# Dense attention: value products of two query tiles as three rounded passes of 256 columns

## The chip, the cores and the metric

One NeuronCore of a Trainium2 chip runs the whole program. The metric is device time in microseconds (us), the median of several executions. Names of engines: PE (TensorE), ACT (ScalarE), DVE (VectorE), POOL (GpSimd), SP (SyncE, which here only issues DMAs).

## The reference

Two transformer blocks run one after the other over 1024 tokens of width 1024; the second block adds 16 meta tokens in front and ends in an expert layer. The change touches only the dense grouped-query attention of the second block and the projection that reads its result:

```
qh = axial_rope(rms_norm_2(qb...)); kh = axial_rope(rms_norm_2(kb...))
# gqa_attention: 8 query heads in 2 groups of 4 that share one key and value head, head width 128
s = einsum('bqngd,bknd->bngqk', qb, k) * hd**-0.5      # 1040 x 1040 for each head
p = softmax(s, axis=-1)
ob = einsum('bngqk,bknd->bqngd', p, v)
yb = einsum('blf,fd->bld', ob, w_branch_b)
merged = sigmoid(ga) * ya + sigmoid(gb) * yb
h = h + einsum('bld,de->ble', merged, w_out)
```

All data is float32. A product on PE is written in one of two ways. An exact product takes float32 operands. A split product rounds each operand to a value PE takes in one pass (fp32r, "hi"), keeps what the rounding left over ("lo"), and adds three passes: hi x hi, hi x lo, lo x hi.

## The kernel before, in words

The dense attention works through the list `B_TILES` (L87): group g (0, 1), head j (0 to 3), query tile t (0 to 7, and a ninth tile of 64 rows with the meta queries of all four heads behind head 3). That makes NB = 66 tiles; a tile is a step of the loop, numbered s, and every engine runs the same loop with its own order written out by hand. Semaphores alone couple the engines.

On PE a step holds, in this order: `scores_b(s + 2)` (9 split passes of 348 columns into banks 0 to 2), on some steps the first half of a woven unit (`unit_b`, 12 passes of 348 columns of a projection, 24 in all), `turn_probs_b(s)` (9 transposes of the probabilities in `EB` into banks 3, 5 and 6), the unit's second half, and `values_b(s - 1)` (9 exact products of 128 columns into bank 7). At t = 3 of a head that has a successor, `query_sums` follows: 8 products of one column into bank 3. The table `B_UNITS` weaves 27 units: on t = 0, 1, 2 of heads 0 to 2 of both groups, and on t = 3 to 5 of head 2 and t = 0 to 5 of head 3 of group 0. So 39 steps have nothing woven in.

ACT copies the transposes to `PTb` (L2449, L2451), then takes the exponential of tile s + 2 (`exp_b`, L2391). At t = 4 it also takes the root for the next head's norm, and splits its queries (`q_hi`, L2382).

DVE does, in a step: `result_b(s - 2)` (bank 7 to `obT`, L2794), `scores_b(s + 2)` (banks 0 to 2 to `EB` with the row's extreme, L2779, after which PE may write banks 0 to 2 again), `divide(s + 1)` (L2786, L2788), and then what the next head needs: three products of the rotation for each woven query or key unit (L2714 to L2718), and at t = 4 the rest of its queries (`q_lo`, L2756), which waits for ACT's `q_hi`.

Behind the attention PE runs eight gate tiles (GB0 on, 24 x 3 passes each), then eight tiles of the second branch (BR0 on), which read `ob_hi` and `ob_lo`, then the output projection. Before the branch starts, ACT writes `ob_hi` from `obT` (L2482) behind its last gate, and DVE subtracts it to get `ob_lo` (L2856). In the gate stage SP loads weights and reads the first branch's product, `mergedT`, back from DRAM (`merged`, L2011). DVE multiplies gate and branch in `L2863` and adds them to `mergedT` in L2866.

Of the kernel before, what the change touches and what calls it, by code (L numbers as in the profile page):

```python
# [6 lines left out]
F32 = mybir.dt.float32  # L7
F32R = mybir.dt.float32r
# [101 lines left out]
B_UNITS = woven_units()  # L110
NORMED = [(GROUP - 2, 5), (GROUP - 1, 0), (GROUP - 1, 1)]
# [77 lines left out]
def build(nc, A, out):  # L189

    ctx = ExitStack()
    with ctx:
# [198 lines left out]
        ob_hi = at("ob_hi", [P, HEADS, TP], uT_at, F32R)  # L391
# [3 lines left out]
        m_lo = at("m_lo", [P, KD, TP], yT_at, F32R)  # L395
        assert ob_end + whole <= yT_at
# [34 lines left out]
        router_wide = at("router_wide", [P, KD, RW], uT_at + 12288)  # L431
        groups = at("groups_sb", [P, NE], uT_at + 16384)
# [27 lines left out]
        def thirds(t):  # L460
# [4 lines left out]
        hid_keep = nc.dram_tensor("hid_keep", (P, NF, T1), F32, kind="Internal").ap()  # L465
        m_keep = nc.dram_tensor("m_keep", (P, KD, TP), F32, kind="Internal").ap()
# [1496 lines left out]
        with nc.Block() as block:  # L1963

            @block.sync
            def _(sp):
# [43 lines left out]
                def merged(c):  # L2010
                    sp.dma_start(mergedT[:, bass.ds(c, 1), :], m_keep[:, bass.ds(c, 1), :]).then_inc(S["m_ld"], 16)  # L2011

                pairs(GB0 + 4, BR0 + 2, merged)
                for c in range(KD - 2, KD):
                    merged(c)
# [162 lines left out]
            def _(act):  # L2178
# [214 lines left out]

                def keep(d, j):
# [39 lines left out]
                act.wait_ge(S["bb_z"], 4)  # L2434
# [1210 lines left out]
```

## Time and profile before

| | us |
|---|---|
| median of 3 runs (3306.51 to 3309.46) | 3307.69 |
| profiled execution, whole | 3307.93 |
| its span in the trace | 3306.1 |
| PE busy / DVE busy / ACT busy in the span | 3206.6 / 1625.8 / 1121.4 |
| dense attention in the trace, first transposes to first gate product | 2144.8 to 2561.9 |
| eight gate tiles | 2561.9 to 2654 |

The profiled execution is 1.8 us longer than its span, and 0.24 us above the median. Times below are on the span's axis. In the trace every exact product shows as two PE instructions. A matmul's recorded duration includes its way through the array, so successive ones overlap in the record; the pitch (start to start) is what one costs in a row of them.

### The profile page before, as it was taken

The numbers are of one execution on the slowest core, as the hardware profiler recorded it, in microseconds if no ns is written. First come the engines' busy times: TensorE is split into PE (matmuls) and PEld (weight loads), VectorE is DVE, ScalarE is ACT, GpSimd is POOL, SyncE is SP. The second block draws the span as 40 slices with busy tenths as digits, with TensorE's granted clock in tenths as the row PEclk, the third lists the DMA queues.
The fourth block names the chain that finished last, engine by engine and source line by source line (L and its number), as shares of the span: only waits on it lengthen the run. The fifth ranks groups of instructions, "written<-read, shape, count | busy, mean of one in ns | idle before, by whom it ended". The sixth has DMA issues, their size and how long they took to land.

```text
span 3306.1 us, 52336 instructions
## 1 busy us (share of the span) xinstructions
PE 3206.6 (97%) x20620; PEld 2859.4 (86%) x20620; DVE 1625.8 (49%) x2700; ACT 1121.4 (34%) x2097; POOL 993.9 (30%) x688
## 2 busy tenths in 40 slices
PE   8999999999999999999999999999999999799997
PEld 6677768788888888999999899999999999799997
DVE  5554556755554545666666633155455043522223
ACT  3433333333322213555555531155455110300002
POOL 3112224787773333222222132200100222122222
PEclk9999999999999999999999999999999999799998
DMA  4000012122224112000000012100000221478888
GB/s 159 26 33 33 33 64 102 64 77 77 77 91 197 50 45 97 20 20 21 26 20 20 14 46 84 65 27 28 25 22 20 90 90 51 180 249 314 309 312 292
DMA packets 80582, 294.98 MB, mean 89 GB/s; under 512 B 11298, under 2 KB 16226, under 8 KB 77200
## 3 DMA queue, kind: packets, MB, share of 16 engines
q1 hardware_dynamic: 67296, 243.92, 20.3%
q0 software_dynamic: 6160, 18.63, 2.3%
q10 hardware_dynamic: 6944, 29.90, 2.3%
q8 instruction: 127, 2.08, 0.3%
q14 instruction: 55, 0.45, 0.0%
HBM read 239.39 MB, written 47.70 MB: 87 GB/s over the span
## 4 chain that ended last, share of the span: by engine, by line
PE 56%; DVE 2%; ACT 1%; issue 1%; DMA 0%; POOL 0%; SPq 0%; POOLq 0%; ACTq 0%; DVEq 0%
PE PS L657 14%; PE PS L3083 7%; PE PS L3536 7%; PE PS L645 5%; PE PS L3147 4%; PE PS L3566 4%; PE PS L3299 4%; PE PS L3114 3%; PE PS L3368 3%; PE PS L3333 3%; PE PS L3148 0%; PE PS L3096 0%; PE PS L3314 0%; PE PS L3369 0%; DVE affT L2936 0%
## 5 line engine op out<-in xcount | busy, mean ns | idle before, releaser
L679 POOL CAST w_hi<-ring 128x1024 fp32r<-128x1024 f32 x130 | 135.4, 1042 | 1563.5 <-PE PS L657 406.4
L681 POOL TENSOR_TENSOR w_lo<-ring,w_hi 128x1024 fp32r<-128x1024 f32 x130 | 332.6, 2558 | 10.4
L2214 ACT ACTIVATE EA<-EA,small_sb 128x1040 f32<-128x1040 f32 x144 | 166.6, 1157 | 186.3 <-DVE small_sb L2632 186.3
L2632 DVE CUSTOM_DVE_ANT_0 EA<-PS,biasH,low_a 128x1024 f32<-128x1024 f32 x128 | 163.6, 1278 | 57.8 <-PE PS L3114 57.8
L3083 PE MATMUL PS<-u_hi,w_hi 128*128 128x348 f32 x504 | 173.5, 344 | 0.0
L3083 PE MATMUL PS<-u_lo,w_hi 128*128 128x348 f32 x504 | 162.1, 322 | 0.0
L3083 PE MATMUL PS<-u_hi,w_lo 128*128 128x348 f32 x504 | 161.8, 321 | 0.0
L1610 DVE TENSOR_TENSOR hid_lo<-hid,hid_hi 128x1024 fp32r<-128x1024 f32 x44 | 91.9, 2128 | 118.7 <-ACT hid_hi L1252 118.7
L1702 PE MATMUL PS<-u_hi,w_hi 128*128 128x512 f32 x352 | 147.2, 418 | 3.0 <-POOL w_lo L681 2.3
L1899 PE MATMUL PS<-t_hi,slot_hi 128*128 128x512 f32 x352 | 138.7, 394 | 5.6 <-DVE t_lo L1511 4.0
L3147 PE MATMUL PS<-Va,PTa 128*128 128x128 f32 (+1 forms) x1152 | 139.9, 275 | 0.0
L1702 PE MATMUL PS<-u_lo,w_hi 128*128 128x512 f32 x352 | 139.3, 396 | 0.0
L1899 PE MATMUL PS<-t_hi,slot_lo 128*128 128x512 f32 x352 | 138.5, 394 | 0.0
L1702 PE MATMUL PS<-u_hi,w_lo 128*128 128x512 f32 x352 | 138.5, 394 | 0.0
L1899 PE MATMUL PS<-t_lo,slot_hi 128*128 128x512 f32 x352 | 138.1, 392 | 0.0
L3147 PEld LDWEIGHTS PS<-Va,PTa 128*128 128x128 f32 (+1 forms) x1152 | 133.7, 181 | 3.1 <-issue 1.7
L3368 PE MATMUL PS<-PTb,Vb 128*128 128x128 f32 (+1 forms) x1056 | 129.4, 276 | 5.5 <-DVE obT L2794 5.5
L2779 DVE CUSTOM_DVE_ANT_0 EB<-PS,zero_sb,rq 128x1044 f32<-128x1044 f32 (+1 forms) x66 | 86.1, 1304 | 91.7 <-PE PS L3333 48.4
L3368 PEld LDWEIGHTS PS<-PTb,Vb 128*128 128x128 f32 x1056 | 124.5, 192 | 6.8 <-issue 6.7
L657 PE MATMUL PS<-u_hi,w_hi 128*128 128x348 f32 (+1 forms) x528 | 124.0, 338 | 4.7 <-POOL u_lo L608 1.9
L2648 DVE SCALAR_TENSOR_TENSOR EA<-EA,small_sb,EA 128x1040 f32<-128x1040 f32 (+1 forms) x72 | 127.0, 1764 | 2.6
L3536 PE MATMUL PS<-xsT,w_gate_sb 128*128 128x130 f32 x1024 | 125.1, 275 | 0.9 <-DVE xsT L2973 0.9
(489 smaller groups left out, 8323.8 us busy)
## 6 DMA issues: line engine op xcount, KB each, us to landing
ring<-in_stream SPq DMA_DIRECT2D x130, 512.0 KB, 3.3
w_gate_sb<-in_w_gate SPq DMA_DIRECT2D x64, 512.0 KB, 7.3
w_up_sb<-in_w_up SPq DMA_DIRECT2D x64, 512.0 KB, 7.3
w_down_sb<-in_w_down SPq DMA_DIRECT2D x64, 512.0 KB, 5.8
gu_raw<-in_gate_up SPq DMA_DIRECT2D x22, 1024.0 KB, 5.4
hid_keep<-hid_out SPq DMA_DIRECT2D x17, 512.0 KB, 2.9
hid<-hid_keep ACTq DMA_DIRECT2D x15, 512.0 KB, 16.2
x_keep<-xT ACTq DMA_DIRECT2D x1, 4176.0 KB, 14.7
```

The costliest lines, as they stand in the source:

```text
L645: return nc.tensor.transpose(out, in_, eye[0:k, 0:k])
L657: last = mm(bank(to_bank, width), w[j][:, c, :], src[:, c, b * width:(b + 1) * width], start=(c == 0 and k == 0), stop=(c == KD - 1 and k ...
L679: pool.tensor_copy(w_hi[j][:, :, :], w_raw[j][:, :, :]).then_inc(S["w_rounded"], 1)
L681: pool.tensor_tensor(w_lo[j][:, :, :], w_raw[j][:, :, :], w_hi[j][:, :, :], ALU.subtract).then_inc(S["w_split"], 1)
L1702: last = mm(bank(2 + half), w[n % 2][:, d, :], src[:, d, half * BANK:(half + 1) * BANK], start=(d == 0 and k == 0), stop=(d == KD - 1 and ...
L1899: last = mm(product_bank(i, s), slots[s][w][:, c, :], operands[s][src][:, c, :], start=(c == 0 and k == 0), stop=(c == HALF - 1 and k == 2))
L2214: act.activation(e[0:m, :], e[0:m, :], ACT.Exp, scale=-1.0, bias=small[0:m, 8 + 2 * par + k:9 + 2 * par + k], accum_out=small[0:m, 12 + 2 ...
L2632: dve.tensor_tensor_reduce(e[0:m, 0:T1], wide(2 * k, T1, m), bias, -1.0, low_a[0:m, t, k:k + 1], ALU.add, ALU.min, low).then_inc(S["aa_max ...
L3083: last = mm(bank(WEAVE, CH), w[slot][:, d, :], src[:, d, columns_of(c)], start=(d == 0 and k == 0), stop=(d == KD - 1 and k == 2))
L3147: mm(bank(7, P, 0, m), PTa[par][:, j, 0:m], Va[:, j, :], start=(j == 0), stop=False)
L3368: mm(bank(7, m), Vb[:, i, :], PTb[s % 2][:, i, 0:m], start=(i == 0), stop=False)
L3536: last = mm(bank(b + 2 * (j % 2), CAP), w[:, j, c, :], xsT[:, c, :], start=(c == 0), stop=(c == KD - 1))
```

## The change

- Tiles are taken in pairs of even and odd t (`VALUE_GROUPS`: 32 pairs, and the two 64-row tiles alone, 34 groups). Both tiles' transposed probabilities lie beside each other, so one product has 256 columns. A group's products stand behind the transposes of the tile that follows it: on t = 2, 4, 6 and on t = 0 of the next head.
- The value product becomes a split product: 27 passes of 256 columns for a pair where two tiles had 18 exact products. The values are split once for each group g (`Vb_hi`, `Vb_lo`, at `value_step(g)`).
- ACT copies a tile's transposes in three pieces to `PT_hi`, rounding them; DVE subtracts each piece from the same bank into `PT_lo` (`lower_probs`, behind `divide`), and PE may write a bank again only after that (`bb_pl` in place of `bb_pt`, also in `query_sums`).
- The result in bank 7 goes to `ob_oh` by ACT and, less that, to `ob_ol` by DVE, and both are stored to DRAM by two DMAs that ACT issues. `obT` and its split ahead of the second branch are gone: SP loads `ob_hi` and `ob_lo` back in the gate stage (16 loads in place of 8), PE waits for all of them ahead of the branch, and ACT then issues the 8 loads of `mergedT`.

```
+VALUE_GROUPS = []
+for s, (_, _, t) in enumerate(B_TILES):
+    if t % 2:
+        VALUE_GROUPS[-1] += (s,)
+    else:
+        VALUE_GROUPS.append((s,))
+VALUED = {steps[-1] + 1: n for n, steps in enumerate(VALUE_GROUPS)}
+RESULT = {steps[-1] + 2: n for n, steps in enumerate(VALUE_GROUPS)}
+STORE = {steps[-1] + 3: n for n, steps in enumerate(VALUE_GROUPS)}
...
SP
-                sp.wait_ge(S["bb_ob"], NB)
-                sp.wait_ge(S["m_st"], 16 * KD)
+                sp.wait_ge(S["m_st"], 16 * KD + 32 * NG)
+                def results(c):
+                    for part, kept in zip((ob_hi, ob_lo), ob_keep):
+                        sp.dma_start(part[:, bass.ds(c, 1), 0:T2].bitcast(F32), kept[:, bass.ds(c, 1), :]).then_inc(S["m_ld"], 16)
...
ACT
+                    if s in STORE:
+                        act.wait_ge(S["bb_ob"], n + 1)
...
+                                act.dma_start(kept[:, GROUP * g + j, t * P:(t + 2) * P], done).then_inc(S["m_st"], 16)
...
+                    if s in RESULT:
+                        act.wait_ge(S["bb_o"], n + 1)
+                        if len(VALUE_GROUPS[n]) == 2:
+                            act.wait_ge(S["m_st"], 16 * KD + 32 * n)
+                        act.activation(ob_oh[:, kept_columns(n)], bank(7, cols.stop), ACT.Copy).then_inc(S["bb_oh"], 1)
...
+                    for i in range(2):
+                        act.wait_ge(S["bb_t"], 3 * s + 2 + i)
+                        act.activation(probs[:, 4 * i:4 * i + 4, cols], bank(5 + i)..., ACT.Copy).then_inc(S["bb_pt"], 1)
...
-                for c in range(HEADS):
-                    act.activation(ob_hi[:, c, :], obT[:, c, :], ACT.Copy).then_inc(S["br_hi"], 1)
+                act.wait_ge(S["m_ld"], 32 * HEADS)
+                for c in range(KD):
+                    act.dma_start(mergedT[:, c, :], m_keep[:, c, :]).then_inc(S["m_ld"], 16)
...
DVE
+                def lower_probs(s):
+                    dve.wait_ge(S["bb_pt"], 3 * s + 1)
+                    dve.tensor_tensor(lo[0:META, NT, cols], bank(3, m, P, META), hi[0:META, NT, cols], ALU.subtract).then_inc(S["bb_pl"], 1)
+                    for i in range(2):
+                        dve.wait_ge(S["bb_pt"], 3 * s + 2 + i)
+                        dve.tensor_tensor(lo[:, tiles, cols], bank(5 + i)..., hi[:, tiles, cols], ALU.subtract).then_inc(S["bb_pl"], 1)
...
PE, turn_probs_b
                     if s:
-                        pe.wait_ge(S["bb_pt"], 2 * s - 1)
+                        pe.wait_ge(S["bb_pl"], 3 * s - 2)
...
+                    for b in range(2):
+                        if s:
+                            pe.wait_ge(S["bb_pl"], 3 * s - 1 + b)
...
PE, value_chunks
+                        for k, (v, probs) in enumerate(((v_hi, hi), (v_hi, lo), (v_lo, hi))):
+                            last = mm(bank(7, cols.stop), v, probs[:, i, cols], start=(i == 0 and k == 0), stop=(i == NT and k == 2))
...
PE, ahead of the second branch
+                pe.wait_ge(S["m_ld"], 32 * HEADS)
...
-                                      None if j else lambda c: pe.wait_ge(S["br_lo"], c + 1))
+                                      None)
```

PE in the dense attention, a step with nothing woven in (group 0, head 0, t = 5), before. L3333 is `scores_b` of tile s + 2, L645 `turn_probs_b`, L3368 and L3369 `values_b`; every such step reads alike:

```order
L3333 MATMUL PS<-k_hi,q_hi 128x348 x3
L3333 MATMUL PS<-k_lo,q_hi 128x348 x3
L3333 MATMUL PS<-k_hi,q_lo 128x348 x3
L645 MATMUL PS<-eye_sb,EB_213 16x128
L645 MATMUL PS<-eye_sb,EB_213 128x128 x8
L3368 MATMUL PS<-PTb_219,Vb 128x128 x8
L3369 MATMUL PS<-PTb_219,Vb_meta_217 128x128
```

PE at the same place after the change, t = 5 and the beginning of t = 6 (L3410 is `scores_b`, L659 the transposes, L3452 `value_chunks`):

```order
L3410 MATMUL PS<-k_lo,q_hi 128x348 x3
L3410 MATMUL PS<-k_hi,q_lo 128x348 x3
L659 MATMUL PS<-eye_sb,EB_214 16x128
L659 MATMUL PS<-eye_sb,EB_214 128x128 x8
L3410 MATMUL PS<-k_hi,q_hi 128x348 x3
L3410 MATMUL PS<-k_lo,q_hi 128x348 x3
L3410 MATMUL PS<-k_hi,q_lo 128x348 x3
L659 MATMUL PS<-eye_sb,EB_212 16x128
L659 MATMUL PS<-eye_sb,EB_212 128x128 x8
L3452 MATMUL PS<-PT_hi_221,Vb_hi 128x256
L3452 MATMUL PS<-PT_lo_223,Vb_hi 128x256
L3452 MATMUL PS<-PT_hi_221,Vb_lo 128x256
```

The step t = 5 has lost its products, and t = 6 has 27 passes behind its transposes, of which the first ones are shown.

DVE at t = 5 of the same head, before: the result, the scores (L2779), the division:

```order
L2794 COPY obT<-PS 128x128
L2779 ISA EB_212,small_sb<-PS,zero_sb,rq_237 128x1044
L2779 ISA small_sb 128x1
L2786 RECIPROCAL small_sb<-small_sb 128x1
L2788 TENSOR_SCALAR EB_211<-EB_211,small_sb 128x1040
```

and after (L2871 is `result_b`, on odd t only; L2835 the scores; L2852 and L2856 `lower_probs`):

```order
L2871 TENSOR_TENSOR ob_ol<-PS,ob_oh 128x256
L2835 ISA EB_213,small_sb<-PS,zero_sb,rq_241 128x1044
L2835 ISA small_sb 128x1
L2842 RECIPROCAL small_sb<-small_sb 128x1
L2844 TENSOR_SCALAR EB_212<-EB_212,small_sb 128x1040
L2852 TENSOR_TENSOR PT_lo_223<-PS,PT_hi_221 16x128
L2856 TENSOR_TENSOR PT_lo_223<-PS,PT_hi_221 128x4x128 x2
```

Three subtractions from PSUM have come in behind the division in every step, and the result's copy has become a subtraction of 256 columns in every second step.

PE at t = 3 of the same head, after, around the one-column products of `query_sums` (L3391):

```order
L3410 MATMUL PS<-k_hi,q_lo 128x348 x3
L659 MATMUL PS<-eye_sb,EB_212 16x128
L659 MATMUL PS<-eye_sb,EB_212 128x128 x8
L3391 MATMUL PS<-ones_sb,sq_b 128x1 x8
L3410 MATMUL PS<-k_hi,q_hi 128x348 x3
L3410 MATMUL PS<-k_lo,q_hi 128x348 x3
L3410 MATMUL PS<-k_hi,q_lo 128x348 x3
L659 MATMUL PS<-eye_sb,EB_213 16x128
```

No value products stand between the transposes and the sums any more; before, they did.

SP in the gate stage, the body of its loop, before:

```order
L672 ISA
L672 DMA ring_60<-in_stream 128x1024
L2011 ISA
L2011 DMA mergedT<-m_keep 128x1044
L672 ISA
L672 DMA ring_61<-in_stream 128x1024
L2011 ISA
L2011 DMA mergedT<-m_keep 128x1044
```

and after:

```order
L686 ISA
L686 DMA ring_60<-in_stream 128x1024
L2042 ISA
L2042 DMA ob_hi<-ob_keep_hi 128x1040
L2042 REGISTER_ALU
L2042 DMA ob_lo<-ob_keep_lo 128x1040
L686 ISA
L686 DMA ring_61<-in_stream 128x1024
```

Each pass of the loop issues two loads more.

## Rows read from the trace of the kernel before

**Rows 1.** Windows: length, busy (instructions) of PE, PEld, DVE, ACT, POOL, clock, DMA.
```profile
2200.00:2250.00 50.00, 48.95 (x379) 48.17 (x378) 25.24 (x55) 25.83 (x43) 3.43 (x2) 1.00 0.08 23
```

**Rows 2.** Timeline, a step with nothing woven in: start, us, engine, line.
```profile
2235.66 0.73 PE L3333 MATMUL PS<-k_hi,q_hi 128*128 128x348 f32 x3
2236.23 0.64 PE L3333 MATMUL PS<-k_lo,q_hi 128*128 128x348 f32 x3
...
2237.18 1.15 PE L645 MATMUL PS<-eye_sb,EB 128*16 128x128 f32 x9
...
2237.49 1.30 DVE L2779 CUSTOM_DVE_ANT_0 EB<-PS,zero_sb,rq 128x1044 f32<-128x1044 f32 x1 [1.26 <-PE PS L645]
2238.16 1.95 PE L3368 MATMUL PS<-PTb,Vb 128*128 128x128 f32 x16
2238.36 1.03 ACT L2451 ACTIVATE PTb<-PS 128x1024 f32<-128x1024 f32 x1 [0.61 <-PE PS L645]
...
2238.92 0.76 DVE L2788 TENSOR_SCALAR EB<-EB,small_sb 128x1040 f32<-128x1040 f32 x1
```

**Rows 3.** Timeline, PE: half a woven unit, and the 64-column products.
```profile
2150.02 0.32 PE L3299 MATMUL PS<-u_hi,w_hi 128*128 128x348 f32 x1
...
2151.78 0.32 PE L3299 MATMUL PS<-u_hi,w_lo 128*128 128x348 f32 x1
...
2559.94 1.97 PE L3368 MATMUL PS<-PTb,Vb 128*128 128x64 f32 x16 [0.47 <-DVE obT L2794]
```

**Rows 4.** DVE: a group by form, and two products of the rotation in the timeline.
```profile
L2794 DVE COPY obT<-PS 128x128 f32<-128x128 f32 x64 | 18.6, 290 | 89.2 <-PE PS L3369 89.2
...
2210.56 0.51 DVE L2714 TENSOR_TENSOR cos_part<-raw_b,cos_sb 128x348 f32<-128x348 f32 x1
...
2210.99 0.51 DVE L2716 TENSOR_TENSOR part_b<-part_b,sin_sb 128x348 f32<-128x348 f32 x1
```

**Rows 5.** Timeline, PE: value products and sums of group 0, head 0.
```profile
2163.04 1.95 PE L3368 MATMUL PS<-PTb,Vb 128*128 128x128 f32 x16
2167.47 1.95 PE L3368 MATMUL PS<-PTb,Vb 128*128 128x128 f32 x16
2169.48 1.84 PE L3314 MATMUL PS<-ones_sb,sq_b 128*128 128x1 f32 x16
2173.68 1.95 PE L3368 MATMUL PS<-PTb,Vb 128*128 128x128 f32 x16
2179.31 2.02 PE L3368 MATMUL PS<-PTb,Vb 128*128 128x128 f32 x16 [1.04 <-DVE obT L2794]
2183.81 1.95 PE L3368 MATMUL PS<-PTb,Vb 128*128 128x128 f32 x16
```

**Rows 6.** Windows and timeline around the last one-column sums (2500.00 to 2501.84).
```profile
2497.99 1.95 PE L3368 MATMUL PS<-PTb,Vb 128*128 128x128 f32 x16
2505.88 2.19 PE L3368 MATMUL PS<-PTb,Vb 128*128 128x128 f32 x16
...
2504.00:2506.00 2.00, 2.00 (x11) 2.00 (x10) 1.65 (x4) 0.27 (x1) 0.00 (x0) 0.50 0.00 0
```

**Rows 7.** Timeline and window, PE at the start of the second branch.
```profile
2658.70 1.21 PE L657 MATMUL PS<-ob_hi,w_hi 128*128 128x348 f32 x3 [4.89 <-DVE ob_lo L2856]
...
2663.19 0.74 PE L657 MATMUL PS<-ob_hi,w_lo 128*128 128x348 f32 x3
...
2658.60:2661.00 2.40, 2.29 (x8) 2.33 (x9) 2.40 (x3) 2.40 (x4) 0.00 (x0) 0.50 0.97 351
```

**Rows 8.** The end of the attention, timeline of PE.
```profile
2557.19 2.05 PE L3368 MATMUL PS<-PTb,Vb 128*128 128x128 f32 x16
...
2561.94 0.72 PE L657 MATMUL PS<-u_hi,w_hi 128*128 128x348 f32 x3
```

**Rows 9.** DMAs of mergedT and m_keep: issues (first, last start), time to landing.
```profile
L2011 SPq DMA_DIRECT2D mergedT<-m_keep x8: 347/348/1051, 2578.1 to 2636.3; - x8
...
DMA to landing us min/median/max: 2.6/3.9/6.6
```

More of the change, by code:

```diff
@@ L358, in build @@
         assert o.at <= tok_at
-        mergedT = at("mergedT", [P, KD, TP], yT_at)
+        mergedT = at("mergedT", [P, KD, TP], uT_at)
         o = Overlay(late_at, top)
-        obT = o.put("obT", [P, HEADS, TP])
-        ob_end = o.at
+        ob_end = late_at + whole
+        ob_oh, ob_ol = (o.put(n, [P, 2 * P + GROUP * META], F32R) for n in ("ob_oh", "ob_ol"))
         q_hi = o.put("q_hi", [P, T2], F32R)
@@ L389, in build @@
         sq_m, qm_f = o.put("sq_m", [P, GROUP * META]), o.put("qm_f", [P, GROUP * META])
[L391 removed]
+        ob_hi = at("ob_hi", [P, HEADS, TP], ob_end + whole, F32R)
         ob_lo = at("ob_lo", [P, HEADS, TP], late_at, F32R)
@@ L2005, in _ @@
                 pairs(GB0 + 2, GB0 + 4)
-                sp.wait_ge(S["bb_ob"], NB)
-                sp.wait_ge(S["m_st"], 16 * KD)
[L2010 to L2015, printed above, removed]
+                sp.wait_ge(S["m_st"], 16 * KD + 32 * NG)
+                def results(c):
+                    for part, kept in zip((ob_hi, ob_lo), ob_keep):
+                        sp.dma_start(part[:, bass.ds(c, 1), 0:T2].bitcast(F32), kept[:, bass.ds(c, 1), :]).then_inc(S["m_ld"], 16)
+                pairs(GB0 + 4, BR0 + 2, results)
+                for c in range(HEADS - 2, HEADS):
+                    results(c)
                 sp.wait_ge(S["w_used"], tile_done(BR0 - 1))
@@ L2469, in _ @@
                         split_queries(*after, 1)
[L2470 to L2473 removed]
+                    if s == value_step(g):
+                        act.wait_ge(S["ob_v"], 3 * g + 1)
+                        act.activation(Vbm_hi[0:META, :], bank(3, P, 2 * P, META), ACT.Copy).then_inc(S["ob_vs"], 1)
+                        for i in range(2):
+                            act.wait_ge(S["ob_v"], 3 * g + i + 2)
+                            act.activation(Vb_hi[:, 4 * i:4 * i + 4, :], bank(5 + i).rearrange("p (t n) -> p t n", n=P), ACT.Copy).then_inc(S["ob_vs"], 1)
+                for s in range(NB, max(STORE) + 1):
+                    result_b(s)
                 with act.Fori(0, KD // 2) as i:
@@ L2849, in _ @@
                         lower_keys(g + 1)
-                result_b(NB - 2)
-                result_b(NB - 1)
-                dve.memset(obT[:, :, T2:TP], 0.0).then_inc(S["pad_set"], 1)
-                for c in range(HEADS):
-                    dve.wait_ge(S["br_hi"], c + 1)
-                    dve.tensor_tensor(ob_lo[:, c, :], obT[:, c, :], ob_hi[:, c, :], ALU.subtract).then_inc(S["br_lo"], 1)
+                for s in range(NB, max(RESULT) + 1):
+                    if s in RESULT:
+                        result_b(s)
+                for part in (ob_hi, ob_lo):
+                    dve.memset(part[:, :, T2:TP].bitcast(F32), 0.0).then_inc(S["pad_set"], 1)
                 with dve.Fori(0, KD // 2) as i:
@@ L3347, in turn_probs_b @@
                     turn(bank(3, m, P, META), e[0:m, T1:T2], m).then_inc(S["bb_t"], 1)
-                    if s:
-                        pe.wait_ge(S["bb_pt"], 2 * s)
-                    if j == 0 and t < 2:
-                        pe.wait_ge(S["ob_vs"], 3 * g + (3 if t else 1))
-                    if B_UNITS.get((g, j, t - 2), (0, VALUES, 0))[1] == KEYS:
-                        pe.wait_ge(S["ob_ksd"], 3 * (g + 1) + t - 4)
-                    for i in range(NT):
-                        last = turn(bank(5 + i // 4, m, (i % 4) * P), e[0:m, i * P:(i + 1) * P], m)
```

170 lines of the change are left out of this document (106 added, 64 removed).

## The prediction

> **What bounds the kernel now.** Start with the windows. In 50 us of the dense attention PE is busy for 48.95, DVE for 25.24 and ACT for 25.83, at clock 1.00 [rows 1]: PE sets the pace, but the two engines that take the new work are already half full. Next the timeline of a step with nothing woven in. PE does scores, transposes and exact value products, and the next step's products start 4.43 us after this one's (2163.04 and 2167.47) [rows 5]. DVE's score pass waits for PE, not PE for DVE [rows 2]. Then the exceptions. Once a head PE stands 1.04 us because DVE is late with a result [rows 5], and at the start of the second branch it stands 4.89 us for `ob_lo` and then runs at clock 0.50 [rows 7]. What the change is worth must be read from these places, step by step.
>
> **Prices.** Exact products: 16 recorded in 1.95 us, the last one's own 0.275 taken off, is a pitch of 0.112; 18 make a tile, 2.01 us, so 4.02 for two. The 64-column ones have the same pitch, (1.97 - 0.28) / 15 = 0.113 [rows 3]: below 128 columns something other than columns sets it. A pass of 348 columns costs (2151.78 - 2150.02) / 11 = 0.160 [rows 3], of which 348 columns at 2.4 GHz (clock 1.00) are 0.145. No row shows a rounded pass of 256 columns. From below it cannot beat the 0.112 just seen for 128 columns twice over; from above it is at most the 0.160 of a longer pass. I take 256 / 2.4 = 0.107 plus the same 0.014 that 348 columns leave over, 0.120, since it is the same kind of instruction. A pair then costs 27 x 0.120 = 3.24 instead of 4.02.
> The Trainium skill, page "TensorE: Matmul & The Clock Gate", section "Back-to-back issue gap", gives columns / 2.4 plus 2.5 ns, which is 109 ns at 256 columns, but 147 at 348, where the row has 160. By the page the pair would cost 2.95 and the 32 pairs 9 us less than in my sum; the row is why I don't take it.
>
> Other terms. Scores: 9 x 0.158 = 1.42 (2236.23 to 2237.18 holds six of them and shows 0.158; the first group starts 0.1 early behind the exact product). Transposes 0.98 (2237.18 to 2238.16). The score pass of DVE starts 0.31 after PE's next instruction, lasts 1.30, and the division starts 1.43 after it [rows 2]. Half a unit: 12 x 0.160 = 1.91. A DVE subtraction of 348 columns takes 0.51 and its successor starts 0.43 after it; the copy of 128 from PSUM takes 0.29 [rows 4]. The slope between them is 1.0 ns a column, so 512 columns take 0.69 and hold DVE for 0.61; the 16-row piece takes at most 0.29. A hand-over between engines I put at 0.15, an estimate from the 0.31 above less what PE needs to drain.
>
> **The ring that replaces PE's pace.** All DVE work that PE waits for now stands in one line. In two steps with nothing woven in, PE's own work falls from 8.86 to 3.24 + 2 x (1.42 + 0.98) = 8.04. But the order sets a longer path. Count from the start of a pair's products: 3.24, scores to 4.66, DVE's score pass 4.97, division 6.40, first small subtraction 7.08, the two large ones 7.29 and 7.90, ended 8.59, hand-over 8.74, the last four transposes 0.44, next products at 9.18. Scores of the tile after it fit in at 6.42 to 7.84. ACT is off this path: its copies end some 2 us after the transposes start, before the division does. So two such steps take 9.18 against 8.86: slower by 0.3, although PE has 0.8 less to do. Where units are woven in, PE's own 3.8 us more a step covers DVE.
>
> **The sum in the attention**, by stretches from one pair's products to the next:
> - t = 0 to 2, two units: 3.24 + 2 x 2.40 + 4 x 1.91 = 15.68 against 4 halves and two whole old steps, 16.5. Gain 0.8, seven times: +5.6.
> - t = 2 to 4 with the sums, nothing woven (five heads): before, 10.64 (2163.04 to 2173.68). Now the sums wait for the small subtraction of tile 3, ended at 7.37 by the ring, so they run 7.5 to 9.3; scores and transposes to 11.7. Loss 1.1, five times: -5.5. The two heads with units there gain 0.8 each: +1.6.
> - t = 4 to 6: before, 10.13 with the stall of 1.04 (2173.68 to 2183.81). After, DVE comes 0.1 later out of `q_lo`, and the result no longer holds up the products of t = 5, as there are none: 9.3. Gain 0.8 five times, and 1.2 for the two other heads: +5.2.
> - t = 6 to the next 0: the next scores wait for DVE till 6.42, then scores, half a unit, transposes, half a unit end at 12.6; before 12.7. Nothing.
> - The last head, nothing woven, four stretches at 0.3: -1.2. Its end: 3.24, a result that ACT and DVE must take off bank 7 (about 1.1), and 27 passes for the 64-row tile, 7.6 against 4.75 [rows 8]: -2.8. The first 64-row tile, 3.24 against 2.0: -1.2. The first step has no products any more: +2.0. Splitting the values twice goes ACT, DVE, PE through banks 3, 5 and 6 (0.6 more each): -1.2.
> Together +2.5 us gained.
>
> **The clock.** One-column sums load PE little. Of seven such stretches one is followed by clock 0.50, and its interval is 7.89 us instead of 6.21, 1.7 lost [rows 6]. After the change PE idles 1.8 us (5.7 to 7.5) ahead of 1.8 us of sums in five heads, a quiet stretch twice as long. I take three of the five as slowed, one of which replaces the one there is: 2 x 1.7 = 3.4 lost. Bounds: 5 x 1.7 less 1.7 lost, or 1.7 gained.
>
> **The second branch.** No copy and no subtraction stands ahead of it. PE gets back 4.89 us, and the slow clock after it: five groups of three passes from 2658.70 to 2663.19 take 4.49 instead of 5 x 0.48, 2.1 us [rows 7]. Together +7.0. Cover: the last loads. SP issues until 2636.3 now [rows 9] and the branch begins at 2653.8; with six loads of 0.52 MB where there were three, 3.1 MB must land in 17 us. At the 351 GB/s of the window in rows 7 that is 9 us. If the cover were gone each us late costs one.
> The stores of a pair are 128 KB each, and the next pair's result waits for them. ACT issues them one step ahead, some 4 us; a load or store of 522 KB lands in 2.6 at best [rows 9], so these should not hold it. ACT's `mergedT` loads start with the branch and are needed 12 us later by DVE (24 x 3 x 0.158); being late there by up to a further 10 us holds nobody, since PE only waits for the gate products. Casting the values, the memsets and ACT's issues lie beside PE's woven units.
>
> **Sum.** 2.5 - 3.4 + 7.0 = 6.1 us. 3307.93 (the profiled execution) - 6.1 = 3301.8, and that execution was 0.24 above the median: 3301.6.
>
> **Rivals.**
> 1. The ring doesn't bind (DVE's pieces or hand-overs are shorter, or PE's transposes start earlier than I count). Then PE's saving stands whole: 32 x 0.78 less 2 x 1.24 is 22.5, plus the stalls of 1.04 taken away, 5, plus 7: 35, so 3273. For it: DVE is half idle over the window. Against it: the path above is made of waits in series, which a mean doesn't see. Part of the way counts here too, 3273 to 3292. Chance 0.17.
> 2. The quiet stretches slow the clock every time, and DVE's pieces don't overlap (0.08 more each, three pieces, about 20 rings: 4.8). 3301.6 + 3.4 + 4.8 = 3310. By the Trainium skill, page "TensorE: Matmul & The Clock Gate", section "Part 1: The HAM clock gate", the half clock is the default and only activity lifts it; by that rule all five would be slowed, and the rows above agree once in seven. Chance 0.17.
> 3. Slower: the pass of 256 columns is dearer than counted. It stands in every ring, 864 passes. My gain of 6.1 is gone at a pitch of 0.120 + 6.1 / 864 = 0.127, and at 0.135 it is slower by over 0.2%. At 0.160, the price of 348 columns, it is 3301.6 + 35 = 3336. Against it: 0.112 is seen for two turns of 128. Chance 0.10.
> 4. The loads of `ob_hi` and `ob_lo` come late and PE stands as it did: the 7.0 are not gained, 3308.6. Chance 0.10.
> My forecast, 3295 to 3308, holds 0.46.
>
> **How the numbers follow.** 0.2% is 6.6 us, about what a measurement of this kernel can tell from no change: faster is under 3301.1, slower over 3314.3. My own case lies half and half about the first bound, 0.24 and 0.22. Rival 1 is faster, 0.17. Rival 2 is same 0.12, slower 0.05; rival 3 slower 0.08, same 0.02; rival 4 same 0.08, slower 0.02. Faster 0.42, same 0.43, slower 0.15. The range leaves out the deeper half of rival 1, most of rival 3 and an edge of rival 2: 3284 to 3316.
>
> **What would show it.** In the changed profile: the value passes at a pitch of 0.120; two steps with nothing woven at 9.2 us; PE idle before `scores_b` and the transposes in them, ended by DVE's score pass and `lower_probs`; the sums started some 1.8 us behind the transposes, and half clock behind some of them; no idle time ahead of the second branch, at clock 1.00. I am wrong if those steps take 8.1 (rival 1), if the pitch is over 0.127, or if PE waits for a DMA at the branch.

## The result, and the profile after

The changed kernel takes 3310.78 us (median of 20 runs, 3304.98 to 3315.37), the kernel before 3306.51 us in its 20 runs on the same chip (3301.56 to 3309.46). The ratio is 1.0014, 95% interval 1.0008 to 1.0021: a little slower, and clear of no change: inside the 0.2% that I had called "same", but the forecast of 3301.6 lay on the other side. The profiled execution has a span of 3313.0 against 3306.1.

Start with the value products, in the timeline of PE: the first two of the 27 passes of a pair and the last.

```profile
2160.66 0.28 PE L3452 MATMUL PS<-PT_hi,Vb_hi 128*128 128x256 f32 x1
2160.78 0.28 PE L3452 MATMUL PS<-PT_lo,Vb_hi 128*128 128x256 f32 x1
...
2163.78 0.28 PE L3452 MATMUL PS<-PT_hi,Vbm_lo 128*128 128x256 f32 x1
```

(2163.78 - 2160.66) / 26 = 0.120, the pitch of the sum. No row of before had this pass; [rows 3] had its two neighbours. Next two bare steps of the last head, PE in the timeline, from behind the products of one pair to the first product of the next (their neighbours before: [rows 2]).

```profile
2525.11 0.64 PE L3410 MATMUL PS<-k_hi,q_hi 128*128 128x348 f32 x3
2525.58 0.64 PE L3410 MATMUL PS<-k_lo,q_hi 128*128 128x348 f32 x3
2526.06 0.64 PE L3410 MATMUL PS<-k_hi,q_lo 128*128 128x348 f32 x3
2526.54 1.14 PE L659 MATMUL PS<-eye_sb,EB 128*16 128x128 f32 x9
2528.22 0.74 PE L3410 MATMUL PS<-k_hi,q_hi 128*128 128x348 f32 x3 [0.53 <-DVE small_sb L2835]
2528.80 0.64 PE L3410 MATMUL PS<-k_lo,q_hi 128*128 128x348 f32 x3
2529.27 0.64 PE L3410 MATMUL PS<-k_hi,q_lo 128*128 128x348 f32 x3
2529.74 1.39 PE L659 MATMUL PS<-eye_sb,EB 128*16 128x128 f32 x9
2530.89 0.37 PE L3452 MATMUL PS<-PT_hi,Vb_hi 128*128 128x256 f32 x1
```

The pair before it began at 2521.78, so the two steps take 9.11; forecast 9.18, before 8.86. PE stands 0.53 for DVE's score pass, and the second transposes take 1.15 instead of 0.98 (2529.74 to 2530.89), because their last four wait for `lower_probs`. The ring is there, of the length forecast.

Now the stretch that decides, the sums of group 0, head 0; its counterpart of before is [rows 5]. Timeline of PE and DVE.

```profile
2165.33 1.14 PE L659 MATMUL PS<-eye_sb,EB 128*16 128x128 f32 x9
...
2167.74 0.27 DVE L2852 TENSOR_TENSOR PT_lo<-PS,PT_hi 16x128 fp32r<-16x128 f32 x1
2167.94 1.27 DVE L2856 TENSOR_TENSOR PT_lo<-PS,PT_hi 128x512 fp32r<-128x512 f32 x2
...
2168.16 3.17 PE L3391 MATMUL PS<-ones_sb,sq_b 128*128 128x1 f32 x16 [1.68 <-DVE PT_lo L2852]
...
2171.19 1.22 PE L3410 MATMUL PS<-k_hi,q_hi 128*128 128x348 f32 x3
...
2172.20 1.07 PE L3410 MATMUL PS<-k_lo,q_hi 128*128 128x348 f32 x3
2173.07 1.07 PE L3410 MATMUL PS<-k_hi,q_lo 128*128 128x348 f32 x3
2173.94 1.86 PE L659 MATMUL PS<-eye_sb,EB 128*16 128x128 f32 x9
2174.30 1.30 DVE L2835 CUSTOM_DVE_ANT_0 EB<-PS,zero_sb,rq 128x1044 f32<-128x1044 f32 x1 [3.40 <-PE PS L3410]
```

And the windows over it (length, busy of PE, PEld, DVE, ACT, POOL, granted clock, DMA).

```profile
2169.00:2171.00 2.00, 2.00 (x11) 2.00 (x11) 1.82 (x6) 0.60 (x1) 0.00 (x0) 0.50 0.00 0
2171.00:2173.00 2.00, 2.00 (x8) 2.00 (x9) 0.00 (x0) 0.27 (x1) 0.00 (x0) 0.50 0.00 0
```

PE waits 1.68 for the small subtraction of tile 3, then the sums take 3.03 instead of 1.8 and scores and transposes 4.36 instead of 2.40, nearly all at the lower of the two clock levels. DVE stands 3.40 and can't help. The five stretches of this kind (first product of step t = 2 to that of t = 4) took 14.89, 13.25, 14.39, 11.69 and 15.14 us. The fourth is the only one at clock 1.00, and it takes the 11.7 of the forecast. Run 9 below shows all five at full clock: 11.70, 11.69, 11.91, 11.69 and 12.99. Against these the four slowed ones lost 3.2, 1.6, 2.5 and 2.1 to the clock.

The fifth is longer at full clock too, because its sums serve the head that ends with the meta queries. They include a ninth product, for those queries, and PE waits for DVE's copy of their squares. PE in the timeline of the changed kernel:

```profile
2507.35 0.37 PE L3394 MATMUL PS<-ones_sb,sq_m 128*64 128x1 f32 x2 [0.87 <-DVE sq_m L2793]
```

With the product itself that makes 1.3 us more in this stretch (12.99 - 11.69 in run 9), and it is no term of the forecast. Before, DVE had made this copy in time: the sums there end after 1.84 without a wait.

At the attention's end, PE in the timeline ([rows 8] before): the last pair, the 64-row tile, the gate stage.

```profile
2563.71 0.21 PE L659 MATMUL PS<-eye_sb,EB 64*16 64x64 f32 x1 [1.09 <-DVE PT_lo L2852]
2564.22 1.06 PE L659 MATMUL PS<-eye_sb,EB 64*128 64x64 f32 x8 [0.29 <-DVE PT_lo L2856]
...
2565.21 0.39 PE L3452 MATMUL PS<-PT_hi,Vb_hi 128*128 128x256 f32 x1
...
2569.72 0.27 PE L3452 MATMUL PS<-PT_hi,Vb_hi 128*128 128x64 f32 x1 [1.02 <-DVE ob_ol L2871]
2569.83 0.28 PE L3452 MATMUL PS<-PT_lo,Vb_hi 128*128 128x64 f32 x1
...
2571.45 0.40 PE L3452 MATMUL PS<-PT_hi,Vb_hi 128*128 128x64 f32 x1
2571.66 0.40 PE L3452 MATMUL PS<-PT_lo,Vb_hi 128*128 128x64 f32 x1
...
2574.01 1.22 PE L671 MATMUL PS<-u_hi,w_hi 128*128 128x348 f32 x3
```

```profile
2571.00:2579.00 8.00, 8.00 (x36) 8.00 (x36) 0.30 (x3) 0.22 (x1) 0.00 (x0) 0.57 0.13 26
```

8.80 us from the last pair to the gate stage instead of 4.75. The pitch of the 64-column passes goes from 0.11 to 0.21 on the way, and the window shows the clock at 0.57 over 8 us. At the start of the second branch ([rows 7] before), timeline and window:

```profile
2669.34 0.74 PE L671 MATMUL PS<-ob_hi,w_hi 128*128 128x348 f32 x3 [1.57 <-ACT gate_b L2535]
```

```profile
2669.30:2672.00 2.70, 2.66 (x17) 2.67 (x18) 0.00 (x0) 0.00 (x0) 2.16 (x1) 1.00 0.92 306
```

1.57 of idle time where there were 4.89, ended by ACT's gate and by no DMA, and full clock behind it. From the gate stage to the end of the span: 739.0 instead of 744.2. The parts of these 5.2 us: 3.3 of idle time and 2.1 of slow clock gained at the branch, 1.9 lost to the slow clock at the start of the gate stage (it takes 93.8 instead of 91.9), and 1.7 gained some 190 us behind the branch, in a part that the change leaves alone: the clock stood there at 0.50 for 6.8 us in the profile before (window 2848 to 2862: 0.76) and for 3.4 in this one (2858 to 2872: 0.87).

**The ledger of the attention**, from the first products' starts in the two profiles (plus is gained):

| stretch | forecast | measured |
| --- | --- | --- |
| first transposes to t = 2 (first step, values, one of the seven) | +2.2 | +1.4 |
| t = 0 to 2, the five others with units | +4.0 | +3.8 |
| t = 2 to 4 with sums, five | -5.5, clock -3.4 | -14.5 |
| t = 2 to 4 with units, two | +1.6 | +1.6 |
| t = 4 to 6 | +5.2 | +4.2 |
| t = 6 to the next 0, and the last head to t = 6 | -1.2 | -1.3 |
| the first 64-row tile, values, to t = 2 of group 1 | -1.0 | -2.9 |
| the end, t = 6 to the gate stage | -2.8 | -5.3 |
| sum | -0.9 | -13.0 |

The -14.5 of the third row is made up of 5.5 for the geometry, as forecast, 1.3 for the wait of the fifth stretch, and 7.7 for the clock: the 9.4 above less the 1.7 that the kernel before lost there.

One execution is a small sample of an event that comes and goes, so I also use all runs. Each run lists span and mean granted clock; span x (1 - clock) is about what it lost to the lower clock (idle time at that clock is counted too, so it is an upper estimate), and the remainder is the time besides it. The clock is listed in steps of 0.001, which is 3.3 us in a single run and averages out over many. The 20 runs of the changed kernel lost 55.4 us (standard error 0.7) and took 3253.7 (0.3) besides; 23 runs of the kernel before, made in the session of experiments 1 to 4, lost 45.7 (0.7) and took 3258.4 (0.4). So the change gained 4.7 besides the clock and paid 9.7 to the clock. To compare, the forecast must be sorted the same way, as 2.1 of its 7.0 for the second branch were a slow clock that goes away: it had 2.5 + 4.9 = 7.4 besides, and 3.4 - 2.1 = 1.3 paid. (Of the 4.9, 1.1 is idle time at the lower clock, which this measure books under the clock.)

### The profile page after: what moved, and what is told of

Its sections match the earlier page's. It is cut to its first block, busy times and chain, and to the rows that moved or that the text cites. A ratio compares the mean times of both kernels' runs of the same rounds, so it can differ in the third digit from the quotient of the medians.

```text
span 3313.0 us, 52109 instructions
## 1 busy us (share of the span) xinstructions
PE 3200.2 (97%) x20350; PEld 2846.7 (86%) x20350; DVE 1714.9 (52%) x2867; ACT 1133.8 (34%) x2189; POOL 995.7 (30%) x688
## 4 chain that ended last, share of the span: by engine, by line
PE 54%; DVE 4%; DMA 1%; ACT 1%; issue 1%; POOL 0%; SPq 0%; POOLq 0%; ACTq 0%; DVEq 0%
PE PS L671 14%; PE PS L3160 7%; PE PS L3626 6%; PE PS L659 5%; PE PS L3224 4%; PE PS L3376 3%; PE PS L3191 3%; PE PS L3656 3%; PE PS L3452 3%; PE PS L3410 3%; DVE EB L2835 1%; PE PS L3225 0%; PE PS L3391 0%; DMA fin<-h_rows 0%; PE PS L3173 0%
## 5 line engine op out<-in xcount | busy, mean ns | idle before, releaser
L2570 ACT ACTIVATE silu_e<-PS 128x130 f32<-128x130 f32 x64 | 18.0, 281 | 314.0 <-PE PS L3626 311.6
L3626 PE MATMUL PS<-xsT,w_up_sb 128*128 128x130 f32 x1024 | 125.0, 274 | 0.0
L671 PE MATMUL PS<-u_lo,w_hi 128*128 128x348 f32 (+1 forms) x528 | 123.1, 337 | 0.0
```

Source lines behind the costliest of these rows:

```text
L671: last = mm(bank(to_bank, width), w[j][:, c, :], src[:, c, b * width:(b + 1) * width], start=(c == 0 and k == 0), stop=(c == KD - 1 and k ...
L3626: last = mm(bank(b + 2 * (j % 2), CAP), w[:, j, c, :], xsT[:, c, :], start=(c == 0), stop=(c == KD - 1))
```

## The experiments

My theory after the result: the geometry of the sum holds, and the quiet stretch around the sums, 1.7 us of idle time and then sums, lowers the clock nearly every time, and each time costs more than the 1.7 I had. Rivals: DVE's ring costs more than counted, or the clock falls for reasons outside the stretch. In this table "clock" is the time lost to it, "besides" the remainder, in us, means over a kernel's 5 to 12 runs (20 for the changed one); the kernel before had 44.4 to 45.7 and 3258.4 to 3258.9 in the four sessions. The standard error of "clock" is 0.7 to 1.5 for the kernels with 11 runs or more, and 1.2 to 2.7 for those with 5 or 6 (2, 4, 6, 7, 10, 11, 12).

| kernel | median us | ratio to before, 95% | clock | besides |
| --- | --- | --- | --- | --- |
| changed | 3310.8 | 1.0008 to 1.0021 | 55.4 | 3253.7 |
| 1 fill ahead of the sums | 3307.8 | 0.9997 to 1.0015 | 51.1 | 3255.2 |
| 2 sums in bank 4, no wait | 3297.6 | 0.9959 to 0.9983 | 45.6 | 3249.9 |
| 3 division first | 3309.7 | 0.9999 to 1.0017 | 54.4 | 3252.3 |
| 4 split, division first | 3295.0 | 0.9956 to 0.9981 | 51.6 | 3242.3 |
| 5 sums 56 columns wide | 3310.7 | 1.0003 to 1.0021 | 53.8 | 3253.8 |
| 6 as 4, sums in bank 4 | 3289.5 | 0.9940 to 0.9967 | 43.4 | 3244.1 |
| 7 as 6, sums 56 wide | 3287.0 | 0.9935 to 0.9963 | 41.4 | 3244.4 |
| 8 fill at the attention's end | 3308.4 | 1.0000 to 1.0019 | 51.4 | 3254.9 |
| 9 as 1, sums 56 wide | 3300.0 | 0.9974 to 0.9991 | 43.2 | 3256.0 |
| 10 split alone | 3290.6 | 0.9944 to 0.9969 | 50.0 | 3239.4 |
| 11 as 7, fill at the end | 3289.9 | 0.9940 to 0.9966 | 43.4 | 3245.2 |
| 12 as 7, DVE's order as changed | 3280.4 | 0.9911 to 0.9938 | 44.6 | 3234.4 |

**1, 5 and 9: what lowers the clock.** First work in the idle time of the five heads with nothing woven in at t = 3 (`fill` returns at once in the two others):

```diff
+                def fill(n, g, j):
...
+                    for _ in range(n):
+                        mm(bank(WEAVE, 2 * P), Vb_hi[:, 0, :], k_hi[:, 0:2 * P], start=True, stop=True)
...
                     if t == 3 and after:
+                        fill(14, g, j)
                         query_sums(*after)
```

> Changed kernel, with 14 idle-time products (256 columns, into the unused bank 4) ahead of the one-column sums of the five heads with nothing woven in there; nothing is left out. Clock theory: the five stretches from t = 2 to 4 took 69.4 us together because four of them lost 1.6 to 3.4 us at half clock behind the 1.7 us of idle time; with PE kept busy each takes 11.7, 58.5 together, the sums 1.8 instead of up to 3.2, no half clock there: 3310.8 - 10.9 = about 3300. Rival (DVE's order sets these stretches whatever the clock): they stay within 1 us of what they were, 3309 to 3311, though the clock is full.

It gave a third of what was expected: 3307.8. The five stretches took 13.28, 13.28, 11.91, 12.69 and 14.53. PE is busy throughout, and yet the clock falls, only later, behind the sums (timeline and windows):

```profile
2171.33 1.92 PE L3391 MATMUL PS<-ones_sb,sq_b 128*128 128x1 f32 x16
2173.11 0.88 PE L3410 MATMUL PS<-k_hi,q_hi 128*128 128x348 f32 x3
...
2171.00:2173.00 2.00, 1.99 (x19) 1.82 (x17) 2.00 (x5) 1.76 (x3) 0.00 (x0) 1.00 0.38 131
2173.00:2175.00 2.00, 2.00 (x11) 2.00 (x11) 1.00 (x4) 0.27 (x1) 0.00 (x0) 0.63 0.00 0
2175.00:2177.00 2.00, 2.00 (x11) 1.84 (x10) 1.12 (x1) 0.43 (x2) 0.00 (x0) 0.52 0.00 0
```

So the idle time isn't the cause alone. Next the sums, at the same time and behind the same wait, but wide (`SUM` is 56):

```diff
-                        last = mm(bank(3, 1, t) if g or j else bank(7, 1, 400 + t), sq_b[:, t * P:(t + 1) * P], ones[:, 0:1], start=True, stop=True)
+                        last = mm(bank(3, SUM, t * SUM) if g or j else bank(7, 1, 400 + t), sq_b[:, t * P:(t + 1) * P], ones[:, 0:SUM if g or j else 1], start=True, stop=True)
```

> Changed kernel, the sums of squares computed into 56 equal columns instead of one, at the same place, behind the same wait, so that 16 to 18 products take the same 1.8 to 2.0 us (64 columns had the pitch of 0.113 that one column has) but do 56 times the work; nothing is left out. Theory 'the one-column products themselves let the clock fall, the idle time ahead of them alone does not': the half clock goes from most of the five stretches, which then take 11.7; lost to the clock 46 us (span times one minus the granted clock) as in the kernel before, instead of 55; 3301. Rival 'the 1.7 us of idle time let it fall': 55 lost as in the changed kernel, 3309 to 3311.

Nothing: 3310.7, and 53.8 lost. The idle time is still there and the clock falls in four of the five stretches; the windows at the sums of head 1, which start at the end of the first one:

```profile
2217.00:2219.00 2.00, 0.32 (x4) 0.30 (x3) 1.97 (x6) 1.98 (x5) 0.00 (x0) 1.00 0.41 150
2219.00:2221.00 2.00, 2.00 (x16) 2.00 (x16) 1.97 (x5) 1.18 (x1) 0.00 (x0) 0.74 0.20 66
2221.00:2223.00 2.00, 2.00 (x9) 2.00 (x9) 0.44 (x3) 0.27 (x1) 0.00 (x0) 0.50 0.00 0
```

Then both edits together:

> Changed kernel with both: 14 idle-time products ahead of the sums, and the sums in 56 columns; nothing is left out. Neither alone brought the clock back whole (51.1 and 53.8 us lost, 55.4 unchanged, 45 before). Theory 'any stretch of waiting or of small exact products lets it fall': with both filled at most 47 lost, 3302 to 3303. Rival 'what lets it fall is not in this stretch's load': 51 lost as with the fill alone, 3307 to 3308.

3300.0, 10.7 less than the changed kernel, and 43.2 lost to the clock. Group 0, head 0 again, timeline and windows of this kernel:

```profile
2166.69 1.92 PE L3468 MATMUL PS<-k_hi,Vb_hi 128*128 128x256 f32 x14
...
2168.62 1.96 PE L3392 MATMUL PS<-ones_sb,sq_b 128*128 128x56 f32 x16
...
2170.39 0.72 PE L3411 MATMUL PS<-k_hi,q_hi 128*128 128x348 f32 x3
```

```profile
2169.00:2171.00 2.00, 2.00 (x19) 2.00 (x18) 1.97 (x5) 1.33 (x2) 0.00 (x0) 1.00 0.10 35
2171.00:2173.00 2.00, 2.00 (x17) 1.93 (x16) 1.09 (x4) 0.61 (x2) 0.00 (x0) 1.00 0.00 0
```

The five stretches: 11.70, 11.69, 11.91, 11.69, 12.99. The execution profiled is the slowest of the twelve (3308.8), but none of its lower clock stands in these stretches. PE does nothing useful in them that it did not do before; the kernel even does more. This shows the main point: at this place idle time alone (run 5) and one-column sums alone (run 1) each leave more than half of the extra loss (53.8 and 51.1, where the changed kernel has 55.4 and the one before some 45), and only with both gone does it go, in the mean of 12 runs and not only in one profile. It also shows the 11.7 of the forecast, and a total near its 3301.6. That closeness is partly luck: the clock term is gone whole, and 2 us more are taken besides the clock (3256.0 against 3253.7).

**2: the same sums without the wait.** They go to bank 4 (`WEAVE`), unused where nothing is woven in, instead of bank 3, which `lower_probs` must leave first:

```diff
-                    if g or j:
-                        pe.wait_ge(S["bb_pl"], 3 * B_TILES.index((g, j - 1, 3) if j else (g - 1, GROUP - 1, 3)) + 1)
+                    before = (g, j - 1, 3) if j else (g - 1, GROUP - 1, 3)
+                    to = 3 if before in B_UNITS else WEAVE
+                    if (g or j) and to == 3:
+                        pe.wait_ge(S["bb_pl"], 3 * B_TILES.index(before) + 1)
                     for t in range(NT):
-                        last = mm(bank(3, 1, t) if g or j else bank(7, 1, 400 + t), sq_b[:, t * P:(t + 1) * P], ones[:, 0:1], start=True, stop=True)
+                        last = mm(bank(to, 1, t) if g or j else bank(7, 1, 400 + t), sq_b[:, t * P:(t + 1) * P], ones[:, 0:1], start=True, stop=True)
```

> Changed kernel, with the sums of those five heads written to bank 4, so that they wait for no subtraction and start right behind the transposes of t = 3; nothing is left out. Theory that the idle time AHEAD of the sums drops the clock: no drop, and the sums fill what was idle; each stretch 10.0 to 10.5 instead of 13.9 on average, 17 us less, 3294. Rival (any quiet stretch of sums and idle time together drops it, whichever comes first): the idle time only moves behind the sums, the clock drops in four of five as before, and what is gained is the 1.7 that no longer lies in series, 5 x 1.7 = 8.5: 3302.

3297.6, between the two expected times, and nearer the mechanism of the theory: four of five stretches took 10.26 to 10.42 at full clock, and 45.6 lost is what the kernel before has. The fifth took 15.14, and the clock falls in it behind another wait (PE, timeline): now that the first eight sums are early, the ninth waits the longer for DVE.

```profile
2494.16 0.38 PE L3397 MATMUL PS<-ones_sb,sq_m 128*64 128x1 f32 x2 [2.79 <-DVE sq_m L2794]
```

The narrow sums of the four others follow the transposes at once. Why they leave the clock alone there and not behind 14 full products (run 1) is open; both counts of five come from one execution each, but the means of all runs (45.6 and 51.1) go the same way.

**3, 4, 10: the ring.** DVE divides tile s + 1 ahead of its score pass of tile s + 2:

```diff
+                    if s + 1 < NB:
+                        divide(s + 1)
                     if s + 2 < NB:
                         scores_b(s + 2)
-                    if s + 1 < NB:
-                        divide(s + 1)
                     lower_probs(s)
```

> Changed kernel, DVE's division of tile s + 1 put ahead of its score pass of tile s + 2; nothing is left out. Ring theory (scores, score pass, division, subtractions, transposes in series set two unwoven steps at 9.1 to 9.2 us): the division leaves the path, and the step is then set by score pass, scores and transposes, about 8.9; some 13 such pairs give 3 us, 3307 to 3308; the quiet stretches' clock drops stay. Rival (PE's waits come from elsewhere, banks or loads): 9.1 to 9.2 as before, 3310 to 3311.

Bare pairs took 8.94, near the 8.9 expected, so the division was on the path. But pairs from t = 4 to 6 went from 9.2 to 10.0. There DVE is late already: `q_lo` waits for ACT's `q_hi`, then comes `result_b`, and the division now stands third ahead of a score pass whose scores PE had issued before 2172.27. DVE in the timeline:

```profile
2171.69 0.83 DVE L2812 TENSOR_TENSOR q_lo<-q_f,q_hi 128x640 fp32r<-128x640 f32 x1 [1.74 <-ACT q_hi L2413]
...
2173.63 1.30 DVE L2835 CUSTOM_DVE_ANT_0 EB<-PS,zero_sb,rq 128x1044 f32<-128x1044 f32 x1
```

The score pass starts 6.11 us behind the pair's first product (2167.52), in the changed kernel 5.19 (2175.55 to 2180.74). Median 3309.7, above the 3307 to 3308 expected: no change from the changed kernel that can be told from zero. Then the value products in two pieces:

```diff
                     if s in VALUED:
-                        value_chunks(VALUED[s], range(NT + 1))
+                        value_chunks(VALUED[s], range(FRONT if VALUED[s] in LATER else NT + 1))
+                    if s in REST_OF:
+                        value_chunks(REST_OF[s], range(FRONT, NT + 1))
```

`FRONT` is 6. The first six of the nine chunks stay on the even step, the rest stand on the odd step behind it (`REST_OF`), and the result is taken off a step later; run 4 also has the division first, run 10 has not.

> As the run with the division first, and the value products of a pair in two pieces: six of nine chunks in the even step, three behind the transposes of the next (odd) step, the result taken off a step later; nothing is left out. If waits in series and the quiet stretch are where the time went: an unwoven pair takes 8.2 to 8.5 instead of 9.15 (PE's own 8.04 nearly bare), and 1.1 us of products stand ahead of the sums, whose idle time shrinks to 0.6: about 12 + 15 us less than the changed kernel, 3284 to 3290, faster than both. Rival (the two engines' hand-overs of the result become the wait, as bank 7 is now taken off a step later, next to the following products): 9.0 or more a pair, 3300 to 3310.

> Changed kernel with the split of the value products alone (DVE's order and the sums' bank as in the changed kernel); nothing is left out. The chain in series is then 3 chunks shorter in front of the score pass (1.1 us), the pair's time is the larger of PE's own 8.04 and 9.15 - 1.08 = 8.07: so 8.1, and the division first adds nothing: 3294 to 3296, as the two together (3295.0). Rival (both are needed, since the division still stands between score pass and subtraction): 8.4 a pair, 4 us more, 3298 to 3300.

With the division first it came at 3295.0, above the 3284 to 3290 expected; the split alone gives 3290.6, below the 3294 to 3296 expected. So the split does the work, and the other costs 3 us besides the clock: a pair from t = 4 to 6 (head 0 of group 0) takes 9.67 with it and 8.94 without. Run 10's bare pairs take 8.06 (3.50 + 4.56), PE's own 8.04. This settles the ring: 13 or so pairs were held up by waits in series, and the products in one piece were part of the series. The split also shortens the idle time before the sums (0.47 in run 4), and yet 51.6 and 50.0 us are lost to the clock: the one-column sums are still there, as in run 1.

**8: the end of the attention.** 8 products in each of PE's last three waits.

> Changed kernel, with three times 8 idle-time products (256 columns, unused bank 4) in the three waits of PE at the end of the attention (1.09, 1.02 and 1.10 us); nothing is left out. Theory: these waits let the clock fall for 7 to 8 us into the gate stage in most executions; filled, the fall goes, 3 to 4 us less to the clock and 0.3 more for filling a little too long in places: 3307 to 3308, and 51 to 52 lost instead of 55. Rival (the fall there is chance): no change, 3310 to 3311.

3308.4, 51.4 lost instead of 55.4, and no lower clock in the profile from 2560 to 2590. Eight of the eleven profiles of kernels with the change and without this edit have a lower clock there, the two with it (8 and 11) none. The clock's share is as expected; besides the clock it costs 1.2 us, not 0.3 (the step before the 64-row tile takes 8.09 instead of 7.04, so the filling is too long). 2.4 us in the median is little beside the spread of the runs, and run 11 gained nothing over run 7.

**6, 7, 11, 12: a version that beats both.**

> The split value products and the division first, plus the sums in bank 4, waiting for no subtraction; nothing is left out. The waits in series are gone with the split (a pair took 8.06 for PE's own 8.04); the wait ahead of the sums, 0.47 us in five heads, goes too: 2.4 us less besides the clock. If the clock then holds as in the run with sums in bank 4 (45.6 lost): 3242.3 - 2.4 + 45.6 + 1.7 around the span = 3287. Rival (the one-column sums let it fall, wherever they stand, 51.6 lost): 3293.

> As the run before it, with the sums in 56 columns each; nothing is left out. If the one-column products let the clock fall, this one loses no more than 44 to 46 us to it, whatever the run with one column does: 3285 to 3288, the fastest of all. Rival (the clock falls for other reasons): the same as the run before it within 2 us.

> Split, division first, sums in bank 4 and 56 columns, and 3 x 8 idle-time products in the waits at the attention's end; nothing is left out. As the run without them, 3287.0; if the half clock at the start of the gate stage is gone in most executions 2 us less, 3285; rival (the fill only takes PE's time there): 3287 to 3288.

> Changed kernel with the split, and the sums in bank 4 in 56 columns; DVE's order as in the changed kernel; nothing is left out. The split alone had 3239.4 us besides the clock, with the division first 3242.3: the early division costs 0.75 in each pair from t = 4 to 6. So without it, and with sums that wait for nothing (2 us less): 3237 to 3239 besides the clock, 41 to 44 lost to it: 3281 to 3285 with the 1.7 around the span, the fastest of all. Rival (the order mattered only together with the sums' place): 3287 as with the division first.

6 and 7 came at 3289.5 and 3287.0: the clock term is back where it was before the change (43.4 and 41.4), and the difference between narrow and wide sums isn't shown with five runs each. Run 6 was expected at 3287. 11 did not gain (3289.9). 12, which leaves DVE's order alone, took 3280.4 us, 0.75% less than the kernel before and 30 us less than the changed one; besides the clock it was better than expected, 3234.4. Two bare steps of it, PE in the timeline:

```profile
2500.04 0.64 PE L3418 MATMUL PS<-k_hi,q_hi 128*128 128x348 f32 x3
...
2501.47 1.14 PE L664 MATMUL PS<-eye_sb,EB 128*16 128x128 f32 x9
2502.36 0.37 PE L3460 MATMUL PS<-PT_hi,Vb_hi 128*128 128x256 f32 x1
...
2504.59 0.64 PE L3418 MATMUL PS<-k_hi,q_hi 128*128 128x348 f32 x3
...
2506.03 1.15 PE L664 MATMUL PS<-eye_sb,EB 128*16 128x128 f32 x9
2506.93 0.37 PE L3460 MATMUL PS<-PT_hi,Vb_hi 128*128 128x256 f32 x1
```

No idle time stands in a row, and 2502.36 to 2506.93 is a step with six chunks, 4.57. In this profile the clock falls once in the attention, from 2479.7 to 2486.5: as in run 2, in the wait for the ninth sum of the fifth stretch.

```profile
2480.36 0.46 PE L3402 MATMUL PS<-ones_sb,sq_m 128*64 128x56 f32 x2 [1.67 <-DVE sq_m L2799]
```

No run takes this wait away.

## Why the prediction was wrong, step by step

- **The step that failed** is the clock: "I take three of the five as slowed, one of which replaces the one there is: 2 x 1.7 = 3.4 lost". Four of five were slowed in the profile, by 3.2, 1.6, 2.5 and 2.1 instead of 1.7 each. The price 1.7 was read where the clock fell behind the sums and stood at 0.50 for 3.4 us (the sums take 1.84 in [rows 5] and in [rows 6]). Now it falls in or right behind them and stands at 0.50 for 6.8 us in three of the four, so that in the first stretch sums, scores and transposes all run at half of it. These five alone paid 7.7 more than before, over the bound of 6.8. All runs together say 9.7, where the whole forecast had 1.3 (3.4 less the 2.1 of the second branch), because the clock also falls in places that I did not count: at the end of the attention (0.57 from 2571 to 2579) and in the second group's start (0.57 from 2380 to 2384). Run 9 shows that the idle time and the light sums of that stretch are together the cause of its share, and gives back 10.7.
- **A wait left out**: the fifth stretch's ninth sum waits for DVE's copy of the meta queries' squares, 1.3 us in the changed kernel.
- By the Trainium skill, page "TensorE: Matmul & The Clock Gate", section "Part 1: The HAM clock gate", the half clock is the default and only activity lifts it. From that rule I had made all five slowed in rival 2; four of five in the changed profile are nearer to that than my three, for which I let one in seven of the kernel before outweigh it. The count depends on what stands around the sums: in run 2 it is one of five.
- **Rival 2** had the outcome, 3310, and half of the reason, so its number is partly luck. Its other half is false: DVE's pieces do overlap, two of 512 columns take 1.27.
- **The pass of 256 columns**, 0.120, the **ring**, 9.18 for 9.11, the **stretch with units**, 15.68 for 15.71, the **sums at full clock**, 11.7 for 11.69: right, each within 0.1. **t = 4 to 6** took 9.2 to 9.3 for 9.3 in the pairs at full clock, but 9.76 and 9.58 in the two that begin at the lower one. Rival 1 (the ring does not bind, 3273) and rival 3 (a dearer pass) are refuted by these rows; run 10 shows what it takes to come to PE's own 8.04 (8.06).
- **The end of the attention** was mis-sized: -2.8 forecast, -5.3 measured. 1.3 of it stands in the step before, which I left out: with no more scores to do, PE waits 1.09 for `lower_probs` and takes 7.04 instead of 5.75. The rest is the lower clock in the 64-column passes.
- **The second branch** was to give 7.0. "PE gets back 4.89 us" failed: 1.57 stay, because PE also waits for ACT's last gate, which `ob_lo` had covered; so 3.3 came back. The slow clock behind it is gone (2.1). Together that is 5.4, of which 1.9 went again to the slow clock at the gate stage's start. The 5.2 of the profile up to its end is no confirmation, as 1.7 of it come from elsewhere. In the twelve kernels run later the stretch from the gate stage to the end took 737.1 to 741.6, against 744.2. Rival 4 (late loads) did not come: PE's wait ends on ACT, not on a DMA.

The shares at the end of the prediction add up to 0.41 faster and 0.44 same, not 0.42 and 0.43; nothing rests on that.

What stays open: why one-column sums lower the clock behind 14 full products and not behind the transposes (run 1 against run 2), whether filling the attention's end is worth its 2 us, and what the version of run 12 would take without the wait for the ninth sum.

## What to carry to other kernels

When a change saves PE work but puts a wait in series beside light work (one-column sums, transposes), price the stretch twice: at full clock, and with everything in it and behind it at half; here that term, 9.7 us, was larger than what the rest gained, 4.7. A batched product saves passes, but in one piece it lengthens a chain through three engines; cut it in two and put the pieces into the two waits. And sum a ring with every wait that an engine's queue puts ahead of the step that matters: the division put first gained 0.2 us in bare pairs and lost 0.8 in those where `q_lo` and `result_b` already stood ahead of it.

## What the runs showed of the chip that I had not expected

- A rounded pass of 64 columns has a pitch of 0.111 us (2569.72 to 2571.28, 14 passes), one of 256 columns 0.120: for a quarter of the columns, 8% less.
- The exact sums take the same time with 56 columns as with one: 1.77 us for 16 recorded products and what follows them (2168.62 to 2170.39 in run 9) against 1.78 (2171.33 to 2173.11 in run 1).
- The lower clock can come where PE has not idled for 9 us: run 1 (PE busy in every row from 2163.84 on, clock 0.50 from 2173.5). In the changed kernel it came 1.6 us into the 64-column passes, which had 1.02 us of idle time ahead of them.
- The clock's share varies from run to run of one kernel: run 9 took 3293.9 to 3308.8, with granted clocks of 0.989 and 0.984 at the ends.
